# Experts of a mixture layer in steps of 512 columns, with weight units of 2048-byte rows

## The chip, the cores and the metric

The kernel runs on one core of a Trainium2 chip. The metric is the device time of one execution in microseconds; lower is better. Engines are named as the profile names them: PE is TensorE, DVE VectorE, ACT ScalarE, POOL GpSimd, SP the engine that issues most DMAs.

## The reference

Two decoder layers over 256 tokens of width 1024, all in float32. Each has a token mixer (three kinds of attention) and a channel mixer: dense in layer 0, eight experts with the best two per token in layer 1. Only the experts matter here:

```python
def _swiglu(u, w_gate, w_up, w_down):
    hid = jax.nn.silu(jnp.einsum('bsd,df->bsf', u, w_gate)) * jnp.einsum('bsd,df->bsf', u, w_up)
    return jnp.einsum('bsf,fd->bsd', hid, w_down)
...
    y = combine[..., 0:1] * _swiglu(u, w_gate[0], w_up[0], w_down[0]).astype(jnp.float32)
    for e in range(1, N_EXPERTS):
        y = y + combine[..., e:e + 1] * _swiglu(u, w_gate[e], w_up[e], w_down[e]).astype(jnp.float32)
```

An expert has 2816 FFN columns, so gate, up and down hold 34.6 MB together.

## The kernel before

**Units.** Weights come from HBM in units of 1 MB, [128, 2048] in float32, into nine slots of the tile `raw`. Products are kept exact by a split into two float32r parts: ACT copies a landed unit into `w_high` (`high`, L611 to L616), DVE subtracts it from `raw` into `w_low` (`low`, L957 to L960), and PE forms three products for each pair of tiles (`three`, L1466 to L1470). `w_high` and `w_low` have three places each, so `high` of unit n waits until PE has used unit n-3. The semaphores `landed[slot]`, `high_done`, `low_done` and `used` count units.

**An expert.** For each expert the rows of at most 128 tokens are gathered (`turn_x`, eight transposes, L1784, of what POOL gathered at L590). The work runs in 11 steps of 256 FFN columns. A step is two gate/up units (rows 0 to 511 and 512 to 1023 of the weights; 256 columns of gate and 256 of up side by side, so each DMA row has 1024 bytes) of 12 matmuls each into one PSUM bank, then `silu` (ACT L809), `mul` (DVE L1257), two transposes of `hidden` (`turn`, L1707), the split `hid` of what they give (ACT L813, DVE L1262), and a down unit (4096-byte rows, 12 matmuls). PE does the down unit of the step before between a step's gate/up units and its transposes. Results are scaled at L923 and added to a table in HBM by a scatter (POOL, L594). `place_slots` computes rows and gates of the next expert. In all an expert is 33 units, 22 gate/up and 11 down.

**Order of the loads.** SP issues them in program order, and each waits for a count of `low_done`, which tells that its slot has been split. Slots 0 and 1 (`FIRST`) hold step 0, slot 2 (`LAST`) the last down unit, and slots 3 to 8 form a ring (`RING_A`, `RING_B`). `expert` (L425) issues units 2 to 7, then the last down unit and the next expert's slots 0 and 1, with needs of `base + 1` and `base + 2`, and then the ring's other steps, each five units back:

```python
                two_steps(gate, up, down, 0, base, 7)
                down_unit(down, LAST, STEPS - 1, base + 2)
                if not last:
                    first_units(moe_w_gate[0, 1:][e], moe_w_up[0, 1:][e], base + FFN_UNITS,
                                lambda k: base + (k + 1))
                with sp.Fori(1, PAIRS) as it:
                    two_steps(gate, up, down, it, base, 5)
```

Across experts all engines loop with `Fori`, on PE with two inner loops over steps (`middle`).

Of the kernel before, what the change touches and what calls it, by code (L numbers as in the profile page):

```python
# [19 lines left out]
F32 = mybir.dt.float32  # L20
# [7 lines left out]
P = 128  # L28
# [7 lines left out]
def hybrid_trunk(nc, x, mix_norm, w_in, forget_bias, head_norm, w_out, ffn_norm,  # L36
# [27 lines left out]
    SPLITS = 3  # L64

# [6 lines left out]
    with ctx:  # L72
# [86 lines left out]
        ffn.close()  # L159

# [118 lines left out]

        NORMED = [2, 6, 8, 10, 14, 16, 18]  # L280

        def mix_landed(layer, i):

            if i >= MIX_UNITS:
                s = (*FIRST, RING_A[0])[i - MIX_UNITS]
                return s, (at_dense, at_moe)[layer][s] + 32
            s = MIX_SLOTS[i % 8]
            return s, at_mix[layer][s] + 16 * (i // 8 + 1)
# [59 lines left out]
        def _(sp):  # L348
# [75 lines left out]

            def expert(e, base, last):  # L425
                gate, up, down = moe_w_gate[0, e], moe_w_up[0, e], moe_w_down[0, e]
                two_steps(gate, up, down, 0, base, 7)


                down_unit(down, LAST, STEPS - 1, base + 2)  # L430
                if not last:
                    first_units(moe_w_gate[0, 1:][e], moe_w_up[0, 1:][e], base + FFN_UNITS,
                                lambda k: base + (k + 1))
                with sp.Fori(1, PAIRS) as it:
                    two_steps(gate, up, down, it, base, 5)

            def experts(base):
                first_units(moe_w_gate[0, 0], moe_w_up[0, 0], base, lambda k: base + k - 7)
                with sp.Fori(0, EXPERTS - 1) as e:
                    expert(e, base + e * FFN_UNITS, False)  # L440
                expert(EXPERTS - 1, base + (EXPERTS - 1) * FFN_UNITS, True)
# [168 lines left out]
        def _(act):  # L610
# [252 lines left out]
            def experts(number):  # L863
# [10 lines left out]
                def opening_next(n, base, need):  # L874

                    silu(1, base + (FFN_UNITS - 1), STEPS + (n + 1) * STEPS)
                    high(RING_A[1], need(RING_A[1], 1), base + (FFN_UNITS + 3), split0)
                    hid(1, STEPS + (n + 1) * STEPS)
                    high(RING_A[2], need(RING_A[2], 1), base + (FFN_UNITS + 4), (split0 + 1) % SPLITS)

                def expert(e, n, base, last):
                    def need(s, t, n=n):
                        each = 16 if s in (LAST, 5, 8) else 32
                        per = 1 if s < 3 else PAIRS
                        return (n * per + t) * each + at_moe[s]

                    first_step = STEPS + n * STEPS
                    number_, count = base + 3 * (STEPS - 1) - 1, first_step + STEPS - 1
                    pairs(base, first_step, 1, need, split0)
                    if last:  # L890
                        high(LAST, need(LAST, 1), base + (FFN_UNITS - 1), (split0 + 2) % SPLITS)
                        silu(1, number_, count)
                        act.wait_ge(take_turned, number + 1)
                        act.activation(give[:, :], bank(6)[:, 0:S], ACT.Copy).then_inc(give_done, 1)
                        hid(1, count)
# [7 lines left out]
                        return  # L903

                    def following(i):
                        slot = (*FIRST, RING_A[0])[i]
                        high(slot, need(slot, 1, n + 1), base + (FFN_UNITS + (-1, 0, 2)[i]), (split0 + (2, 0, 2)[i]) % SPLITS)

                    following(0)
                    silu(1, number_, count)  # L910
                    split_x(n + 1)
                    following(1)
                    hid(1, count)
                    high(LAST, need(LAST, 1), base + (FFN_UNITS + 1), (split0 + 1) % SPLITS)
                    following(2)
                    opening_next(n, base, lambda s, t: need(s, t, n + 1))
                    act.wait_ge(slots_known, n + 2)
                    for half in range(2):
                        if half == 0:
                            act.wait_ge(y_half_out, n + 1)  # L920
                        else:
                            act.wait_ge(used, base + (FFN_UNITS + 2))
                        act.activation(x_rows[:, half * HALF:(half + 1) * HALF], bank(4 + half), ACT.Copy,  # L923
                                       scale=y_gate[:, 0:1]).then_inc(y_ready, 1)

                n0 = number * EXPERTS
                if number:

                    for i, slot in enumerate((*FIRST, RING_A[0])):
                        per = 1 if slot < 3 else PAIRS  # L930
                        high(slot, (n0 * per + 1) * 32 + at_moe[slot], unit0 + i, (split0 + i) % SPLITS)
                split_x(n0)

                def need0(s, t):
                    each = 16 if s in (LAST, 5, 8) else 32
                    per = 1 if s < 3 else PAIRS
                    return (n0 * per + t) * each + at_moe[s]

                opening(unit0, unit0, STEPS + n0 * STEPS, 1, need0, split0)
                with act.Fori(0, EXPERTS - 1) as e:  # L940
                    expert(e, e + n0, unit0 + e * FFN_UNITS, False)
                expert(EXPERTS - 1, n0 + EXPERTS - 1, unit0 + (EXPERTS - 1) * FFN_UNITS, True)
# [13 lines left out]
        def _(dve):  # L956
# [377 lines left out]
            def experts(number):  # L1334
# [44 lines left out]

                def expert(e, n, base, last):  # L1380
                    first_step = STEPS + n * STEPS
# [3 lines left out]
                    for it in range(PAIRS - 1):  # L1385
                        two(base, first_step, it, 1, split0)
                        if it == 2 and not last:
                            slots_of(e + 1, n + 1)
                    step(base + 3 * (STEPS - 2) - 1, first_step + STEPS - 2, RING_B, 1, split0)
                    count = first_step + STEPS - 1  # L1390
                    if last:
                        low(LAST, base + (FFN_UNITS - 1), (split0 + 2) % SPLITS)
                        mul(1, count)
                        hid(1, count)
# [9 lines left out]
                    low(FIRST[0], base + (FFN_UNITS - 1), (split0 + 2) % SPLITS)  # L1404
                    mul(1, count)
                    low_x(n + 1)
                    low(FIRST[1], base + FFN_UNITS, split0)
                    hid(1, count)
                    low(LAST, base + (FFN_UNITS + 1), (split0 + 1) % SPLITS)
                    low(RING_A[0], base + (FFN_UNITS + 2), (split0 + 2) % SPLITS)  # L1410
                    opening(base + FFN_UNITS, first_step + STEPS, 1, split0)

                if number:

                    chain(dve.tensor_scalar(rank[:, :, :], rank[:, :, :], -float(slots), None, ALU.add))
                    for i, slot in enumerate((*FIRST, RING_A[0])):
                        low(slot, unit0 + i, (split0 + i) % SPLITS)
# [8 lines left out]
                opening(unit0, STEPS + n0 * STEPS, 1, split0)  # L1426
                slots_of(0, n0)
                with dve.Fori(0, EXPERTS - 1) as e:
# [16 lines left out]
        def _(pe):  # L1445
# [317 lines left out]
            def experts(number):  # L1763
# [3 lines left out]
                _, gate_up_part, gate_up, down, turn = channel(1, split0)  # L1767
# [36 lines left out]
                def opening(base, first_step):  # L1804

                    turn(first_step)
                    gate_up(2, base + 2)

                def opened(base, first_step):

                    down(4, base + 4, first_step, True, False)
                    turn(first_step + 1)

                def middle(base, first_step, j0, j1):

                    with pe.Fori(j0, j1) as j:
                        number_ = base + j * 3 - 1
                        gate_up(2, number_)
                        down(4, number_ + 2, first_step + j - 1, False, False)
                        turn(first_step + j)  # L1820

                def expert(n, base, last):
                    first_step = STEPS + n * STEPS
                    middle(base, first_step, 2, 6)
                    if not last:
                        place_slots(n + 1)
                    else:
                        turn_take()
                    middle(base, first_step, 6, STEPS - 1)
                    number_ = base + 3 * (STEPS - 1) - 1  # L1830
                    gate_up(2, number_)
                    if not last:
                        turn_x(n + 1)
                    down(4, number_ + 2, first_step + (STEPS - 2), False, False)
                    turn(first_step + (STEPS - 1))
                    if not last:
                        pe.wait_ge(x_high_done, n * 2 + 4)
                        pe.wait_ge(x_low_done, n * 2 + 4)
                        gate_up_part(0, 2, base + (FFN_UNITS - 1))
                        gate_up_part(1, 0, base + FFN_UNITS)  # L1840
                        down(1, base + (FFN_UNITS + 1), first_step + (STEPS - 1), False, True)
                        opening(base + FFN_UNITS, first_step + STEPS)
# [55 lines left out]
```

## Time and profile before

| what | value |
|---|---|
| median of 3 runs | 1300.48 us (1298.68 to 1300.73) |
| profiled execution | 1301.83 us |
| its span | 1300.1 us |
| mean granted clock of TensorE | 0.987 |
| PE, DVE, ACT busy | 96%, 75%, 63% of the span |
| HBM read | 354.49 MB |

The span runs from the first to the last instruction. The slices of the page cut it into 40 parts of 32.5 us. The first 15 hold layer 0 and the mixer of layer 1, the experts run from about 507 to 1285 us. PE's busy time counts a pipelined matmul to its modelled end, so 96% is not its peak.

### The profile page before, as it was taken

Reading aid. Unit: us, or ns where it says so; the run is one execution under the profiler, and the core shown is the slowest. Engines: PE = TensorE matmul, PEld = TensorE weight load, DVE = VectorE, ACT = ScalarE, POOL = GpSimd, SP = SyncE. Lnnn points to the kernel's source line nnn. Section 1 sums busy time; section 2 is a strip of 40 time slices with the busy share of each in tenths; the row PEclk is TensorE's granted clock in tenths of the full one; section 3 lists DMA queues with packets and bytes.
Section 4 is the critical chain, followed back from the end, with each engine's and each line's share of the span. In section 5 each row is a group of like instructions: output and inputs, shape, how many; then the busy total and the mean of one; then the engine's idle time right before and its main releaser. Section 6 shows DMA issues by size and latency. Waiting matters only on the chain.

```text
span 1300.1 us, 18404 instructions
## 1 busy us (share of the span) xinstructions
PE 1248.1 (96%) x6242; PEld 1041.8 (80%) x6242; DVE 969.6 (75%) x945; ACT 813.6 (63%) x789; POOL 96.0 (7%) x126
## 2 busy tenths in 40 slices
PE   8998999999899989999999999999999999999995
PEld 7997778888689978888787787788787787787884
DVE  5756655544554567989889889889889889889885
ACT  4375343444346545777777677777677677677773
POOL 5100100000110102000000000000000000000000
PEclk9999999999999989999999999999999999999998
DMA  9732255567454326999999999999999999999991
GB/s 323 261 114 97 76 173 190 194 191 248 154 166 130 98 81 241 367 367 340 355 369 368 354 370 368 354 371 368 354 371 368 354 371 368 354 371 368 360 365 73
DMA packets 269034, 362.88 MB, mean 279 GB/s; under 512 B 12100, under 2 KB 231236, under 8 KB 268996
## 3 DMA queue, kind: packets, MB, share of 16 engines
q1 hardware_dynamic: 264820, 347.19, 79.3%
q0 software_dynamic: 4176, 15.21, 3.9%
q8 instruction: 22, 0.36, 0.1%
q14 instruction: 16, 0.13, 0.0%
HBM read 354.49 MB, written 7.86 MB: 279 GB/s over the span
## 4 chain that ended last, share of the span: by engine, by line
PE 52%; SPq 27%; DMA 6%; DVE 5%; issue 4%; ACT 4%; POOL 0%; ACTq 0%; DVEq 0%; POOLq 0%
SPq L382 20%; PE psum L1468 15%; PE psum L1470 15%; PE psum L1469 15%; SPq L388 7%; DMA raw<-in_moe_w_up 5%; ACT w_high L616 2%; DVE w_low L959 2%; PE psum L1707 1%; PE psum L1495 1%; PE psum L1598 1%; DMA gain<-in_mix_norm 1%; PE psum L1451 1%; DVE rows L970 0%; PE psum L1787 0%
## 5 line engine op out<-in xcount | busy, mean ns | idle before, releaser
L959 DVE TENSOR_TENSOR w_low<-raw,w_high 128x2048 fp32r<-128x2048 f32 x329 | 754.4, 2294 | 192.1 <-ACT w_high L616 187.5
L616 ACT ACTIVATE w_high<-raw 128x2048 fp32r<-128x2048 f32 x329 | 630.1, 1916 | 170.1 <-PE psum L1470 100.0
L1468 PE MATMUL psum<-w_high,act_high 128*128 128x512 f32 x1008 | 407.1, 404 | 5.9 <-DVE act_low L977 3.3
L1470 PE MATMUL psum<-w_high,act_low 128*128 128x512 f32 x1008 | 396.0, 393 | 0.0
L1469 PE MATMUL psum<-w_low,act_high 128*128 128x512 f32 x1008 | 395.7, 393 | 0.0
L1468 PEld LDWEIGHTS psum<-w_high,act_high 128*128 128x128 f32 x1008 | 190.9, 189 | 51.1 <-issue 5.9
L1470 PEld LDWEIGHTS psum<-w_high,act_low 128*128 128x128 f32 x1008 | 190.8, 189 | 41.5
L1469 PEld LDWEIGHTS psum<-w_low,act_high 128*128 128x128 f32 x1008 | 191.3, 190 | 36.5
L1468 PE MATMUL psum<-w_high,hid_high 128*128 128x512 f32 x440 | 172.2, 391 | 2.5 <-DVE hid_low L1262 2.5
L1470 PE MATMUL psum<-w_high,hid_low 128*128 128x512 f32 x440 | 171.7, 390 | 0.0
L1469 PE MATMUL psum<-w_low,hid_high 128*128 128x512 f32 x440 | 171.3, 389 | 0.0
L1468 PEld LDWEIGHTS psum<-w_high,hid_high 128*128 128x128 f32 x440 | 82.6, 188 | 20.8 <-issue 4.1
L809 ACT ACTIVATE gated<-psum 128x256 f32<-128x256 f32 (+1 forms) x99 | 40.2, 406 | 90.1 <-PE psum L1470 90.1
L1470 PEld LDWEIGHTS psum<-w_high,hid_low 128*128 128x128 f32 x440 | 82.6, 188 | 17.3
L1469 PEld LDWEIGHTS psum<-w_low,hid_high 128*128 128x128 f32 x440 | 82.6, 188 | 16.7
L813 ACT ACTIVATE hid_high<-psum 128x256 fp32r<-128x256 f32 (+1 forms) x99 | 40.3, 407 | 78.9 <-PE psum L1707 78.9
L1468 PE MATMUL psum<-act_high,w_high 128*128 128x256 f32 x256 | 73.9, 289 | 0.0
L1470 PE MATMUL psum<-act_high,w_low 128*128 128x256 f32 x256 | 72.4, 283 | 0.0
L1469 PE MATMUL psum<-act_low,w_high 128*128 128x256 f32 x256 | 72.4, 283 | 0.0
L1262 DVE TENSOR_TENSOR hid_low<-psum,hid_high 128x256 fp32r<-128x256 f32 (+1 forms) x99 | 44.4, 449 | 22.4 <-ACT hid_high L813 22.4
L1257 DVE TENSOR_TENSOR hidden<-gated,psum 128x256 f32<-128x256 f32 (+1 forms) x99 | 44.1, 445 | 22.7 <-ACT gated L809 22.7
L1707 PE MATMUL psum<-ident,hidden 128*128 128x128 f32 x220 | 40.8, 275 | 9.4 <-DVE hidden L1257 9.4
(224 smaller groups left out, 868.8 us busy)
## 6 DMA issues: line engine op xcount, KB each, us to landing
raw<-in_moe_w_gate SPq DMA_DIRECT2D x176, 512.0 KB, 9.4
raw<-in_moe_w_up SPq DMA_DIRECT2D x176, 512.0 KB, 9.6
raw<-in_moe_w_down SPq DMA_DIRECT2D x88, 1024.0 KB, 10.2
raw<-in_w_in SPq DMA_DIRECT2D x24, 1024.0 KB, 8.9
raw<-in_dense_w_gate SPq DMA_DIRECT2D x22, 512.0 KB, 4.0
raw<-in_dense_w_up SPq DMA_DIRECT2D x22, 512.0 KB, 5.0
raw<-in_dense_w_down SPq DMA_DIRECT2D x11, 1024.0 KB, 4.9
raw<-in_w_out SPq DMA_DIRECT2D x8, 1024.0 KB, 5.3
```

The costliest lines, as they stand in the source:

```text
L382: sp.dma_start(raw_view(s, 4)[:, :, c0:c0 + 256], src).then_inc(landed[s], 16)
L388: sp.dma_start(raw_view(s, 2), src).then_inc(landed[s], 16)
L616: act.activation(w_high[:, split, :], raw[:, slot, :], ACT.Copy).then_inc(high_done, 1)
L809: act.activation(gated[:, 0:blocks, :], psum[:, 0:blocks, 0:256], ACT.Silu).then_inc(activated, 1)
L813: act.activation(hid_high[:, :, 0:blocks * P], bank(2)[:, 0:2 * blocks * P] .rearrange("p (c s) -> p c s", c=2), ACT.Copy).then_inc(hid_hi ...
L959: dve.tensor_tensor(w_low[:, split, :], raw[:, slot, :], w_high[:, split, :].bitcast(F32), ALU.subtract).then_inc(low_done, 1)
L1257: dve.tensor_tensor(hidden[:, 0:blocks, :], gated[:, 0:blocks, :], psum[:, 0:blocks, 256:512], ALU.mult).then_inc(hidden_done, 1)
L1262: dve.tensor_tensor(hid_low[:, :, 0:blocks * P], bank(2)[:, 0:2 * blocks * P].rearrange("p (c s) -> p c s", c=2), hid_high[:, :, 0:blocks ...
L1468: pe.matmul(dst, lhs_high, rhs_high, start=first, stop=False)
L1469: pe.matmul(dst, lhs_high, rhs_low, start=False, stop=False)
L1470: return pe.matmul(dst, lhs_low, rhs_high, start=False, stop=last)
L1707: ins = pe.transpose(bank(2)[:, d0:d0 + P], hidden[:, t, c * P:(c + 1) * P], ident[:, :])
```

## The change

Within an expert, step 0 keeps its form (256 columns; gate and up side by side in slots 0 and 1), and the other 2560 columns become five wide steps of 512. A wide step has six units: gate rows 0 to 511, gate rows 512 to 1023, a down unit, up rows 0 to 511, up rows 512 to 1023, a down unit. A gate or up unit holds 512 columns of one matrix, fetched by one DMA with rows of 2048 bytes. Gate goes to PSUM bank 0, up to bank 7; `silu`, `mul` and `hid` work on 512 columns, and one turn has four transposes. The two down units in a step are those of the step before. All steps are written out instead of looped; the loop over experts stays. The order of the loads changes with their needs. Dense layer and mixers stay as they are.

```diff
+            def wide_unit(w, i, j, k0, need):
+                sp.wait_ge(low_done, need)
+                s, _ = moe_unit(i)
+                c0 = 256 + 512 * (j - 1)
+                src = w.rearrange("(k p) f -> p k f", p=P)[:, k0:k0 + 4, c0:c0 + 512]
+                sp.dma_start(raw_view(s, 4), src).then_inc(landed[s], 16)
+
+            def opening_units(gate, up, down, base, back):
+                for c, (w, k0) in enumerate(((gate, 0), (gate, 4), (up, 0), (up, 4))):
+                    wide_unit(w, 2 + c, 1, k0, base - back[c])
+                down_unit(down, moe_unit(6)[0], 0, base - back[4])
+
             def expert(e, base, last):
...
-                two_steps(gate, up, down, 0, base, 7)
-                down_unit(down, LAST, STEPS - 1, base + 2)
+                for j in range(2, WIDE + 1):
+                    b = wide(j)
+                    back = (2, 4, 3, 5, 6, 7) if j == 2 else [b + c - 5 for c in range(6)]
+                    wide_unit(gate, b, j, 0, base + back[0])
+                    wide_unit(gate, b + 1, j, 4, base + back[1])
+                    down_unit(down, moe_unit(b + 2)[0], 2 * (j - 1) - 1, base + back[2])
+                    wide_unit(up, b + 3, j, 0, base + back[3])
+                    wide_unit(up, b + 4, j, 4, base + back[4])
+                    down_unit(down, moe_unit(b + 5)[0], 2 * (j - 1), base + back[5])
+                    if j < 4 and not last:
+                        gate_up_unit(moe_w_gate[0, 1:][e], moe_w_up[0, 1:][e], FIRST[j - 2], 0, 4 * (j - 2), base + 2)
+                    if j == 4:
+                        down_unit(down, LAST, STEPS - 2, base + 2)
+                down_unit(down, WIDE_SLOTS[0], STEPS - 1, base + (wide(WIDE) + 1))
                 if not last:
-                    first_units(moe_w_gate[0, 1:][e], moe_w_up[0, 1:][e], base + FFN_UNITS,
-                                lambda k: base + (k + 1))
-                with sp.Fori(1, PAIRS) as it:
-                    two_steps(gate, up, down, it, base, 5)
+                    opening_units(moe_w_gate[0, 1:][e], moe_w_up[0, 1:][e], moe_w_down[0, 1:][e], base + FFN_UNITS,
+                                  (5, 6, 4, 3, 2))
```

`WIDE` is 5, `wide(j)` is 7 + 6 (j - 2), the first unit of wide step j; units b to b + 5 lie in slots 3 to 8, units 2 to 6 in slots 5, 4, 6, 7, 8. DVE's order in a wide step, and PE's:

```diff
+                    for j in range(2, WIDE + 1):
+                        b = wide(j)
+                        for i in (b + 3, b + 4, b + 5):
+                            wide_low(n, base, i)
+                        if j < WIDE:
+                            wide_low(n, base, b + 6)
...
+                        wide_mul(512, bank(7), base + (b + 5), step0 + j)
+                        if j < WIDE:
+                            wide_low(n, base, b + 7)
+                            wide_hid(512, step0 + j)
+                            wide_low(n, base, b + 8)
...
+                        columns(0, 0, split_of(b), base + b)
+                        columns(0, 1, split_of(b + 1), base + (b + 1))
+                        down(0, split_of(b + 2), base + (b + 2), step0 + (j - 1), False, False)
+                        columns(7, 0, split_of(b + 3), base + (b + 3))
+                        columns(7, 1, split_of(b + 4), base + (b + 4))
+                        if j == WIDE and not last:
+                            turn_x(n + 1)
+                        down(2, split_of(b + 5), base + (b + 5), step0 + (j - 1), False, False)
+                        turn(4, step0 + j)
```

## Rows read from the trace of the kernel before

**Rows 1.** The page, 40 slices: busy tenths of the DMA engines, GB/s.

```profile
DMA  9732255567454326999999999999999999999991
GB/s 323 261 114 97 76 173 190 194 191 248 154 166 130 98 81 241 367 367 340 355 369 368 354 370 368 354 371 368 354 371 368 354 371 368 354 371 368 360 365 73
```

**Rows 2.** Source view of L1787: min/median/max ns, first and last start in us.

```profile
L1787 PE MATMUL psum<-ident,x_rows x56: 270/272/273, 596.4 to 1184.0; 128*128 128x128 f32 x56
```

**Rows 3.** Timeline, 540 to 560 us, of PE, DVE, SP: start, us, instruction.

```profile
545.19 0.39 PE L1468 MATMUL psum<-w_high,hid_high 128*128 128x512 f32 x1
547.92 0.38 PE L1707 MATMUL psum<-ident,hidden 128*128 128x128 f32 x2
556.33 0.38 PE L1707 MATMUL psum<-ident,hidden 128*128 128x128 f32 x2
557.14 0.48 PE L1468 MATMUL psum<-w_high,act_high 128*128 128x512 f32 x1
544.62 2.29 DVE L959 TENSOR_TENSOR w_low<-raw,w_high 128x2048 fp32r<-128x2048 f32 x1 [0.17 <-ACT w_high L616]
547.17 0.37 SPq L382 DMA_DIRECT2D raw<-in_moe_w_gate  x1
```

**Rows 4.** Windows: length, busy us by engine, PE clock, DMA share, GB/s.

```profile
24.00:42.00 18.00, 18.00 (x92) 14.26 (x91) 11.55 (x13) 7.00 (x6) 0.00 (x0) 1.00 1.10 348
46.00:52.00 6.00, 6.00 (x53) 6.00 (x52) 5.63 (x11) 2.40 (x2) 0.00 (x0) 1.00 1.05 386
722.00:724.00 2.00, 1.01 (x5) 0.51 (x3) 2.00 (x2) 1.46 (x1) 0.00 (x0) 1.00 1.03 412
716.00:719.00 3.00, 3.00 (x15) 2.46 (x14) 2.76 (x3) 0.58 (x1) 0.00 (x0) 1.00 1.04 237
10.00:14.00 4.00, 4.00 (x24) 4.00 (x23) 2.24 (x3) 3.02 (x4) 3.50 (x8) 0.59 1.05 402
```

**Rows 5.** Windows of expert 0 and of one later period.

```profile
507.00:596.00 89.00, 88.63 (x410) 73.28 (x409) 78.37 (x70) 63.62 (x51) 2.35 (x1) 1.00 1.06 359
694.00:792.00 98.00, 96.14 (x435) 77.65 (x433) 85.10 (x65) 72.17 (x60) 4.76 (x2) 1.00 1.08 364
```

**Rows 6.** ACT's waits, 596 to 1184 us, then 507 to 596: us, times, longest.

```profile
ACT w_high L616 <- DMA raw<-in_moe_w_up: 57.7, 48, 3.1
...
ACT w_high L616 <- PE psum L1470: 9.7, 11, 2.3
```

**Rows 7.** Timeline, 719 to 725 us, of ACT, DVE, PE (in brackets: idle before).

```profile
719.61 1.92 ACT L616 ACTIVATE w_high<-raw 128x2048 fp32r<-128x2048 f32 x1 [3.03 <-DMA raw<-in_moe_w_up]
723.77 0.42 DVE L1257 TENSOR_TENSOR hidden<-gated,psum 128x256 f32<-128x256 f32 x1
724.24 0.44 PE L1707 MATMUL psum<-ident,hidden 128*128 128x128 f32 x2 [1.23 <-DVE hidden L1257]
```

**Rows 8.** Lines by form, 600 to 1250 us: busy us, mean ns, idle before.

```profile
L1367 DVE TENSOR_TENSOR act_low<-psum,act_high 128x512 fp32r<-128x512 f32 x12 | 7.7, 683 | 0.0
L871 ACT ACTIVATE act_high<-psum 128x512 fp32r<-128x512 f32 x12 | 6.5, 595 | 0.3
```

**Rows 9.** Timeline of DVE at the start of expert 0: `low` of unit 3.

```profile
514.03 2.29 DVE L959 TENSOR_TENSOR w_low<-raw,w_high 128x2048 fp32r<-128x2048 f32 x1
```

**Rows 10.** Tile view of raw, 372 to 398 us: four units of `w_out`, issued singly.

```profile
DMA to landing us min/median/max: 4.9/5.0/5.3
```

**Rows 11.** Timeline of PE at the end of the last expert.

```profile
1280.31 0.38 PE L1707 MATMUL psum<-ident,hidden 128*128 128x128 f32 x2
1281.71 0.47 PE L1468 MATMUL psum<-w_high,hid_high 128*128 128x512 f32 x1 [1.02 <-DVE hid_low L1262]
```

**Rows 12.** Page, queues (packets, MB, share); waits of the run (us, times, longest).

```profile
q8 instruction: 22, 0.36, 0.1%
...
PEld psum L1468 <- issue: 10.0, 25, 1.7
```

**Rows 13.** The page, DMA issues: count, KB each, median us to landing.

```profile
raw<-in_moe_w_gate SPq DMA_DIRECT2D x176, 512.0 KB, 9.4
```

## What the change should do

> **What bounds the kernel now.** I read the slices of the page first: before 500 us the DMA engines are busy some half of the time, from slice 17 on nine tenths or more at 340 to 370 GB/s [rows 1]. The diff touches only that second part, the eight experts, so I asked how long an expert lasts. The eight transposes of `turn_x` run once per expert; of seven sets the first transpose of all starts at 596.4 and the last of all at 1184.0, 0.8 behind its own set's first, so six periods take 586.8 us, 97.8 us each [rows 2]. Two resources compete for it.
>
> TensorE: a down unit of 12 matmuls takes 2.73 us (545.19 to 547.92, 0.2275 each), a step of three units and two transposes 8.41 us (547.92 to 556.33) [rows 3]. An expert is 11 steps (92.5), the slot matmuls (0.68 more than a bare turn, which lasts 0.13 to the next matmul) and `turn_x` (0.8): 94.0 us. The later experts are 3.8 us slower, expert 0 is not: TensorE is busy 88.63 of its 89 us [rows 5].
>
> DMA: in stretches that hold one kind of unit only, the engines move 348 GB/s with 1024-byte rows, 386 with 2048 (`w_out` units), 412 with 4096 (down units) [rows 4]. Per unit of 1.049 MB that is 3.01, 2.71 and 2.55 us. Now 22 x 3.01 + 11 x 2.55 = 94.3 us; the remaining 3.5 of the 97.8 are the gather and the scatter that Pool sends into the same engines (2.3 of it the scatter: 237 GB/s for some 4 us where 348 would flow [rows 4], and its own half MB). The DMA share in an expert is 1.08, between the 1.03 and 1.10 of those full stretches [rows 4, 5]. And ScalarE waits for landings in the later experts (57.7 us over six periods), in expert 0 only for TensorE [rows 6]. So **DMA bounds periods 1 to 6 by 3.8 us over TensorE**. How it reaches TensorE is seen at 719.6: a unit lands late, `high` 1.92, `low` 2.29, then `mul`, which stands behind that `low` on VectorE, and the transposes wait 1.23 us for it [rows 7].
>
> **The change, part by part.** I number the units of an expert by their place in `low_done`: -2, -1 (slots 0 and 1), 0, 1 (last two downs of the expert ahead), 2 to 30; x(n) is TensorE's start of unit n.
>
> Wide rows. Of 22 gate/up units 20 get 2048-byte rows: 20 x (3.01 - 2.71) = 6.0 us less DMA work, 97.8 to 91.8 per expert. I take 2.71 because it was measured with the engines' queues full and lies where packets of 1024 and 4096 bytes put it; the extreme on the cheap side is that of an isolated unit stream (2.60, the 403 GB/s of the 10 to 14 us stretch [rows 4]), on the dear side 3.01, no gain at all.
>
> Here a rule of the Trainium skill speaks against the change: "DMA: Bandwidth & Descriptors", section "Specifications", gives about 358 GB/s per core as the limit of HBM, by which a wide unit would cost an estimated 2.93. The stretches at 386 and 412 GB/s speak against it here (one core runs).
>
> Engines. The count of matmuls and of hidden transposes (22) is the same. Six turns replace eleven: one of two and five of four transposes. A bare step's turn costs 0.23 over the 36 matmuls, two more transposes 0.22: 0.2 + 5 x 0.46 against 11 x 0.23, nothing. `silu`, `hid` and `mul` of 512 columns cost what `act_high` and `act_low` of that shape do, 0.60 and 0.68, against 0.38 and 0.42 [rows 8]: 6 sets instead of 11, some 1.5 us less on VectorE per expert, which is not the bound. TensorE's floor remains 94.1. I followed ScalarE and VectorE through a wide step: `low` of unit b+6 ends 1.3 us before the transposes can start, then `mul` 0.68: 0.5 us are left; after the turn `hid` delays the `high` of b+8, 0.5 us are left as well. At a landing in time nothing new stalls. Ahead of expert 0 one unit less lies ready (seven, not eight), which costs nothing: unit 7 is wanted five units behind unit 2, 14 us, and lands in 5.0 [rows 10]. In later experts the boundary gets two downs between the last gate/up and the small turn, so a wait of that turn goes.
>
> The order of loads, which is where the gain is given back. Before, slots 0, 1 and 2 of the next round are filled right at the start of an expert, while the ring waits for slots. After, they come behind steps 2, 3 and 4. The ring has a hole at the boundary: unit 6 is issued once unit 30 is split, unit 7 only at `low` of unit 1 (`base+2`), unit 8 only at that of unit 3 (`base+4`), as slot 4 holds unit 3. Those are four and two units of TensorE's time, with one unit of DMA work between them and nothing else queued on SP. From unit 8 on the queue never empties until unit 25 has landed, so the distance is a sum:
> - `low` of unit 3 ends 1.3 us before x(3): `high` starts 0.3 after x(1), and 0.04 + 1.92 + 2.29 follow; x(3) is 5.8 after x(1). (0.8 in expert 0 [rows 9].) SP issues 0.2 later, as it does now [rows 3], and a unit of 2048-byte rows on idle engines takes 5.0 us to land [rows 10]: unit 8 lands at x(3) + 3.9.
> - Behind it: downs 9, 12, 15, 18, 21, 24 (6 x 2.55 = 15.3), wide units up to 25 (11 x 2.71 = 29.8), slots 0 and 1, which keep 1024-byte rows (6.0), slot 2 (2.55), gather and scatter (3.5): 57.2. Unit 25 lands at x(3) + 61.1.
> - Landing to `high` 0.1, `high` 1.92, `low` 2.33, `mul` 0.68, the transposes 0.1 later and 0.4 long: x(25) = x(3) + 66.6. TensorE alone would need 22 x 2.73 + 4 x 0.46 + 0.68 = 62.6.
> - From x(25) units land no slower than TensorE takes them, so the rest is its floor: 11 x 2.73 + 0.46 + 0.8 + 0.2 = 31.5 to the next x(3).
>
> **Period: 66.6 + 31.5 = 98.1 us**, against 97.8. DMA work is 91.8 of it, 6 us are idle, about 3 ahead of each of units 7 and 8. Ends: 96.9 with 2.60 per wide unit; 99.3 if `mul` and `hid` slip by the margin of 0.5 in two steps.
>
> The whole. Expert 0: `low` of unit 3 ends at 514.03 + 2.29 = 516.3 [rows 9], unit 8 lands at 521.5, unit 25 (no scatter yet, -2.3) at 576.4, x(25) = 581.9; with x(3) 0.8 behind that `low`, at 517.1, the floor would be 579.7, so expert 0 loses 2.2 which it doesn't lose now. Six periods: 1170.5. To x(3) of the last expert 1202.0. It has no slots 0 and 1 to fill, 6.0 less DMA work, and is TensorE's: 62.6 + 0.5 (its steps are 8.5 now), then six units and the exposed end. There the transposes at 1280.31 are followed by matmuls at 1281.71 after `hid_high` and `hid_low` [rows 11]; with 512 columns and two more transposes 2.1 instead of 1.4. 1265.1 + 16.4 + 2.1 = 1283.6, two downs 5.5: 1289.1, against 1284.5 now (1281.71 + 12 x 0.2275 and 0.1), so 4.6 us more. What follows is unchanged. The profiled execution took 1301.83 (span 1300.1), 1.35 above the median of the runs; 1300.5 + 4.6 = **1305**, and with the ends of the period, 6 x (-1.2 to +1.2), 1298 to 1312.
>
> Programs written out. TensorE's loop over experts grows from 204 matmuls and transposes to 432. If the longer body no longer stays on the chip, each return of the loop fetches it again. Nothing in the trace shows a body that long. Its ends: nothing (fetched ahead) and the 9.4 us that a DMA behind the full queue takes to land [rows 13], at seven returns. I take nothing, the nearer row: 22 blocks of code were fetched in this run, 0.36 MB, while the weight loads of L1468 waited 10.0 us for issue in all, 1.7 at most [rows 12]. The Trainium skill ("Runtime: NRT & Kernel Launch", "Instruction fetch mechanics") gives PE a store of 128 KiB, in which this body would fit.
>
> **The rivals.**
> - B: TensorE becomes the bound. The hole costs nothing since the backlog carries over it (a faster issue, a shorter way from issue to landing, a scatter that falls into it), and the period is 94.1. For it: expert 0 holds this pace, and DMA work of 91.8 fits. Against: the gates leave DMA no backlog at unit 7. x(25) of expert 0 at 579.7, six periods 1144.3, the rest (134.2) as above: span 1278.5, time **1279**.
> - C: half way: lands sooner than I sum, period 95 to 97: 1286 to 1298.
> - D, slower: wide rows move no faster than 1024-byte ones behind a full queue. Then each wide unit costs 3.01, the chain grows by 11 x 0.3 = 3.3 in seven experts: **1328**. It decides from about 2.80 per wide unit on (11 x 0.09 x 7 = 7 us, 1312). For it: rows of `w_out` are packed otherwise than an expert's; against: 386 lies between 348 and 412 as the packet sizes do. That the change doesn't form 2048-byte rows would look the same.
> - E, slower: the fetch of the longer loop, some 2 us in seven returns: **1319**.
>
> **How the numbers follow.** Mine 0.55, B 0.20, C 0.10, D 0.08, E 0.07. The likeliest gives 1305, own range 1298 to 1312. The range of 8 in 10 takes in B and C and leaves out D and E: 1278 to 1315. Measurements tell 0.2% (2.6 us) from no change, so the lines lie at 1297.9 and 1303.1. Faster: B, C and 0.04 of mine, 0.34. Same: 0.15 of mine. Slower: 0.36 of mine, D and E, 0.51.
>
> **What would show it.** The distance of the `turn_x` sets: 98.1 (94.1 for B, 101.4 for D). DMA's share over an expert down from 1.08 to about 1.0, with two dips of some 3 us just behind each boundary, at landings of units 7 and 8. GB/s above 370 between them, and 386 in stretches of wide units. A wait of the transposes for `hidden` of 2 to 4 us in all ahead of units 19 and 25, none at the boundary; in expert 0 too. The end: 2.1 us between last transposes and downs. I am wrong if ScalarE hardly waits for landings (then B), if wide stretches stay at 348 GB/s (D), or if TensorE waits right at the loop's return for issue (E).

## The result and the profile after

The changed kernel takes 1312.65 us (median of 4 runs, 1311.15 to 1317.11) against 1300.61 us for the kernel before: a ratio of 1.0101, 95% interval 1.0074 to 1.0127. It is **slower by 1.0%**, clear of the interval. The profiled execution took 1312.24 us with a span of 1310.5, 10.4 more than before.

The page of the changed kernel, against [rows 1]: the busy tenths of DMA and the GB/s now show a dent in each expert, between values near 400. A row not shown before is TensorE's granted clock.

```profile
PEclk9999999999899989999989999989999989999998
DMA  9732255557452226998998998998998998998991
GB/s 324 253 114 100 80 193 187 181 182 252 143 175 83 97 81 235 385 399 297 379 398 299 375 397 316 374 397 303 372 396 324 371 396 304 372 395 328 378 397 47
```

The rate did rise, and it isn't kept up. The source view of the `turn_x` transposes, which is L1951 now, against [rows 2]:

```profile
L1951 PE MATMUL psum<-ident,x_rows x56: 271/273/273, 595.0 to 1189.4; 128*128 128x128 f32 x56
```

Less the 0.8 us within the last set, six periods take 593.6 us, 98.9 each (before 97.8). A period is the time from one set to the next, so one expert. One by one they are 99.8, 98.3, 99.7, 97.9, 100.0 and 97.9: three near 98.05, where 98.1 was forecast, and three 1.8 us longer.

Windows of the changed kernel around one boundary, then of stretches at full queue, then of one period, against [rows 4, 5]. Columns: length, busy us of PE, PEld (TensorE's weight loads), DVE, ACT and POOL, PE clock, DMA share, GB/s.

```profile
704.00:708.00 4.00, 4.00 (x19) 3.30 (x18) 3.63 (x3) 2.89 (x3) 0.00 (x0) 1.00 0.18 16
708.00:711.00 3.00, 3.00 (x16) 2.46 (x15) 2.84 (x2) 2.20 (x2) 0.00 (x0) 1.00 0.87 328
711.00:713.00 2.00, 2.00 (x10) 1.66 (x9) 1.31 (x3) 2.00 (x4) 0.00 (x0) 1.00 0.22 16
...
732.00:738.00 6.00, 6.00 (x28) 4.95 (x27) 4.59 (x3) 4.06 (x3) 0.00 (x0) 1.00 1.06 387
741.00:747.00 6.00, 6.00 (x30) 5.00 (x29) 5.62 (x4) 4.41 (x4) 0.00 (x0) 1.00 1.06 394
...
694.00:792.00 98.00, 94.33 (x433) 77.45 (x431) 83.74 (x54) 70.42 (x50) 5.51 (x2) 1.00 0.98 357
```

This is the hole. For 4 us and again for 2 us the engines move 16 GB/s; between them lies unit 7 alone. SP's timeline shows why: nothing is issued from 693.85 on until unit 7 at 706.29, and unit 8, the second of the pair in that row, not before 711.7.

```profile
693.85 0.37 SPq L419 DMA_DIRECT2D raw<-in_moe_w_down  x1
706.29 5.79 SPq L461 DMA_DIRECT2D raw<-in_moe_w_gate  x2
712.33 0.37 SPq L419 DMA_DIRECT2D raw<-in_moe_w_down  x1
```

The two idle stretches stand where the forecast had them, ahead of units 7 and 8; it gave some 3 us to each. Once the queue is full, wide units run at 387 GB/s, as the `w_out` units did (386), and mixed with down units at 394. Over a period the share falls from 1.08 to 0.98 and the rate from 364 to 357 GB/s.

Where TensorE pays is read from its timeline: first its start of unit 3 in this expert, then the transposes ahead of units 19 and 25 (the ends of wide steps 3 and 4), and unit 25 itself. In brackets is its idle time.

```profile
712.80 0.39 PE L1599 MATMUL psum<-w_high,act_high 128*128 128x512 f32 x1
...
759.72 0.66 PE L1930 MATMUL psum<-ident,hidden 128*128 128x128 f32 x4 [1.96 <-DVE hidden L1474]
...
779.01 0.66 PE L1930 MATMUL psum<-ident,hidden 128*128 128x128 f32 x4 [1.62 <-DVE hidden L1474]
779.42 0.47 PE L1599 MATMUL psum<-w_high,act_high 128*128 128x512 f32 x1
```

It is the chain of [rows 7] with four transposes: a unit lands late, and `high`, `low` and `mul` follow. ScalarE's row for unit 25 (774.12) and VectorE's `mul` (778.27):

```profile
774.12 1.92 ACT L669 ACTIVATE w_high<-raw 128x2048 fp32r<-128x2048 f32 x1 [2.92 <-DMA raw<-in_moe_w_gate]
...
778.27 0.68 DVE L1474 TENSOR_TENSOR hidden<-gated,psum 128x512 f32<-128x512 f32 x1
```

Unit 25 starts at 779.42, unit 3 started at 712.80, so x(25) - x(3) is **66.6 us, as forecast**; in the other two short periods it is 66.2.

The three long periods have something that the forecast had no term for. Windows of 7 us in the changed kernel: behind the wait of 1.97 us at 660.0, behind its like two and four experts later, and, in the last row, behind the wait at 759.7.

```profile
660.00:667.00 7.00, 6.99 (x22) 5.93 (x23) 5.24 (x6) 2.40 (x2) 0.25 (x1) 0.51 1.05 395
858.00:865.00 7.00, 6.99 (x22) 5.93 (x23) 5.25 (x6) 2.40 (x2) 0.23 (x1) 0.51 1.05 395
1056.00:1063.00 7.00, 7.00 (x22) 5.94 (x23) 5.17 (x6) 2.40 (x2) 0.35 (x1) 0.51 1.05 396
...
759.00:766.00 7.00, 6.28 (x33) 5.40 (x34) 6.17 (x9) 4.77 (x4) 0.00 (x0) 1.00 1.05 392
```

At a clock of 0.51, so at 1.2 of 2.4 GHz, 22 matmuls lie in 7 us, against 33 in the last row. TensorE's timeline shows it in the distance of single matmuls, 0.42 us (0.23 elsewhere). The last two rows are the start of the down unit behind units 19 and 20, in this expert and in the next:

```profile
660.01 1.00 PE L1930 MATMUL psum<-ident,hidden 128*128 128x128 f32 x4 [1.97 <-DVE hidden L1474]
...
663.37 0.63 PE L1599 MATMUL psum<-w_high,act_high 128*128 128x512 f32 x1
663.79 0.63 PE L1600 MATMUL psum<-w_low,act_high 128*128 128x512 f32 x1
...
669.86 0.39 PE L1599 MATMUL psum<-w_high,hid_high 128*128 128x512 f32 x1
...
766.35 0.39 PE L1599 MATMUL psum<-w_high,hid_high 128*128 128x512 f32 x1
```

From the transposes to that down unit it is 9.85 us (660.01 to 669.86) against 6.63 (759.72 to 766.35), so the lower clock costs 3.2 us. The period grows by only 1.8, because in those experts the wait ahead of unit 25 (1.3 to 1.6 us in the short periods) is gone: TensorE gets there later than its weights.

### The profile page after: what moved, and what is told of

Its sections match the earlier page's. It is cut to its first block, busy times and chain, and to the rows that moved or that the text cites. A ratio compares the mean times of both kernels' runs of the same rounds, so it can differ in the third digit from the quotient of the medians.

```text
span 1310.5 us, 17144 instructions
## 1 busy us (share of the span) xinstructions
PE 1247.6 (95%) x6242; PEld 1050.9 (80%) x6242; DVE 959.9 (73%) x865; ACT 803.0 (61%) x709; POOL 95.4 (7%) x126
## 4 chain that ended last, share of the span: by engine, by line
PE 67%; DMA 14%; DVE 7%; ACT 5%; issue 3%; SPq 2%; POOL 0%; DVEq 0%; POOLq 0%; ACTq 0%
PE psum L1599 20%; PE psum L1601 20%; PE psum L1600 20%; DMA raw<-in_moe_w_gate 14%; ACT w_high L669 4%; DVE w_low L1043 3%; SPq L413 2%; PE psum L1930 1%; PE psum L1626 1%; PE psum L1729 1%; DVE hidden L1474 1%; DMA gain<-in_mix_norm 1%; PE psum L1582 1%; DVE rows L1054 0%; PE psum L1951 0%
## 5 line engine op out<-in xcount | busy, mean ns | idle before, releaser
L940 ACT ACTIVATE hid_high<-psum 128x512 fp32r<-128x512 f32 (+1 forms) x48 | 26.9, 560 | 39.2 <-PE psum L1930 39.2
L1930 PE MATMUL psum<-ident,hidden 128*128 128x128 f32 x176 | 29.1, 286 | 21.3 <-DVE hidden L1474 21.1
L1599 PEld LDWEIGHTS psum<-act_high,w_high 128*128 128x128 f32 x256 | 49.0, 191 | 0.4
L1600 PEld LDWEIGHTS psum<-act_low,w_high 128*128 128x128 f32 x256 | 49.0, 191 | 0.2
L1601 PEld LDWEIGHTS psum<-act_high,w_low 128*128 128x128 f32 x256 | 49.0, 191 | 0.0
```

The costliest lines, as they stand in the source:

```text
L940: act.activation(hid_high_row[:, 0:width], bank(2)[:, 0:width], ACT.Copy).then_inc(hid_high_done, 1)
L1599: pe.matmul(dst, lhs_high, rhs_high, start=first, stop=False)
L1600: pe.matmul(dst, lhs_high, rhs_low, start=False, stop=False)
L1601: return pe.matmul(dst, lhs_low, rhs_high, start=False, stop=last)
L1930: ins = pe.transpose(bank(2)[:, cs], hidden_row[:, cs], ident[:, :])
```

## The experiments

Two theories stood for the lost gain. One is that of the prediction: the new order of the loads leaves DMA idle at an expert's boundary, and from unit 8 to unit 25 the time is the sum of the loads. The other is that the wide steps themselves (512-column operations, written-out code) hold the engines up. A third question came with the result: the 5.8 us of span beyond the forecast, and whether the clock explains them.

### Fill the hole (e1)

Slots 0, 1 and 2 are loaded at the start of an expert, ahead of unit 7.

```diff
+                a, b_, c_ = (1, 2, 2) if first else (-1, 0, 1)
+                if not last:
+                    gate_up_unit(moe_w_gate[0, 1:][e], moe_w_up[0, 1:][e], FIRST[0], 0, 0, base + a)
+                    gate_up_unit(moe_w_gate[0, 1:][e], moe_w_up[0, 1:][e], FIRST[1], 0, 4, base + b_)
+                down_unit(down, LAST, STEPS - 2, base + c_)
                 for j in range(2, WIDE + 1):
...
-                    if j < 4 and not last:
-                        gate_up_unit(moe_w_gate[0, 1:][e], moe_w_up[0, 1:][e], FIRST[j - 2], 0, 4 * (j - 2), base + 2)
-                    if j == 4:
-                        down_unit(down, LAST, STEPS - 2, base + 2)
...
-                with sp.Fori(0, EXPERTS - 1) as e:
+                expert(0, base, False, True)
+                with sp.Fori(1, EXPERTS - 1) as e:
```

> The changed kernel with one edit in SP's order: slots 0, 1 of the next expert and slot 2 are loaded at the start of an expert (needs base-1, base, base+1; for expert 0 base+1, base+2, base+2), where its ring has nothing to issue, instead of behind wide steps 2, 3 and 4. Theory (the hole in the order of the loads costs the gain): the sum from unit 8 to unit 25 loses 8.6 us of DMA work, 58 us against TensorE's floor of 62.6, so the period falls from 98.1 to 94.1-94.6, the waits of the transposes ahead of units 19 and 25 go, and the time is 1279 to 1284 us, faster than both kernels. Rival (wide steps themselves stall the engines: mul and hid of 512 columns, or the written-out loop): order doesn't matter, the period stays at 98 and the time at 1308 to 1313.

Measured: 1278.93 us, ratio 0.9836 (0.9818 to 0.9853), **faster than both kernels**. The transposes' view and a window of one period in e1:

```profile
L1953 PE MATMUL psum<-ident,x_rows x56: 270/272/273, 591.1 to 1156.1; 128*128 128x128 f32 x56
```

```profile
685.00:779.00 94.00, 94.00 (x434) 77.92 (x433) 83.74 (x55) 70.73 (x49) 5.56 (x2) 1.00 1.04 379
```

The period is (1156.1 - 0.8 - 591.1) / 6 = 94.0 us. TensorE is busy 94.00 of 94.00 us, ScalarE waits for no landing in six periods, and the full clock holds over them. The wide steps cost nothing of their own. DMA's share of 1.04 (1.03 to 1.10 in full stretches [rows 4]) says that it is nearly full as well.

### Rows of 1024 bytes, in either order (e2, e5)

```diff
-                sp.dma_start(raw_view(s, 4), src).then_inc(landed[s], 16)
+                for h in (0, 256):
+                    sp.dma_start(raw_view(s, 4)[:, :, h:h + 256], src[:, :, h:h + 256]).then_inc(landed[s], 16)
```

The counts of `landed` are raised to match. e2 is the changed kernel with this, e5 is e1 with it.

> The changed kernel, but each gate or up unit of 512 columns is fetched by two DMAs of 256 columns, so with 1024-byte rows; order, needs and compute stay. Theory (between units 8 and 25 the time is the sum of the loads): 11 wide units cost 3.01 instead of 2.71 us, the undisturbed period grows by 3.3 us to 101.4, time 1312.65 + 7 x 3.3 = 1336, 1332 to 1342 with more or fewer stretches at the lower clock. Rival (the hole's length alone sets the loss, row width is hidden): no change, 1309 to 1316.

Measured for e2: 1343.53 us, ratio 1.0325 (1.0306 to 1.0343), a period of (1215.3 - 0.8 - 599.0) / 6 = 102.6. Its transposes, and the windows of the experts as a whole:

```profile
L1954 PE MATMUL psum<-ident,x_rows x56: 271/272/273, 599.0 to 1215.3; 128*128 128x128 f32 x56
```

```profile
507.00:1320.00 813.00, 772.19 (x3427) 633.24 (x3426) 667.69 (x432) 558.36 (x386) 26.94 (x16) 0.97 1.01 342
```

The direction and most of the size are the theory's (1336), and the rival (no change) falls; the time lies 1.5 us above the range. TensorE's waits in these periods are longer (3.2 us at most), and it runs at 1.2 GHz once in each, 0.97 on average over the experts. Yet the lower clock isn't what the theory lacks here. The `high` of unit 25 still waits for its landing, and unit 25 starts 5.3 us behind that `high`, as in the changed kernel (774.12 to 779.42):

```profile
785.50 1.92 ACT L672 ACTIVATE w_high<-raw 128x2048 fp32r<-128x2048 f32 x1 [1.37 <-DMA raw<-in_moe_w_gate]
...
790.81 0.47 PE L1602 MATMUL psum<-w_high,act_high 128*128 128x512 f32 x1
```

So the loads still set the time: x(25) - x(3) is 70.6 to 71.4 in the six periods, some 4.5 more than the 66.2 to 66.6 of the short ones, where 3.3 was forecast. What makes them that much dearer is open.

> The kernel of e1 (slots 0, 1, 2 loaded in the hole) with its wide units fetched as in e2, by two DMAs with 1024-byte rows. Theory (DMA work is what bounds once the hole is filled): 22 x 3.01 + 11 x 2.55 + 3.5 = 97.8 us per expert, as in the kernel before, so a period of 97.8 to 98.3 and a time of 1299 to 1306 us, within 0.4% of before; then wide steps by themselves cost nothing and 2048-byte rows are worth 3.8 us per expert where the order is right. Rival (wide steps save or cost time on the engines): period below 97 or above 99.

Measured for e5: 1303.88 us, ratio 1.0026 (1.0015 to 1.0037), a period of 97.7:

```profile
L1956 PE MATMUL psum<-ident,x_rows x56: 270/272/273, 591.4 to 1178.3; 128*128 128x128 f32 x56
```

With the hole filled and old rows the experts are what they were before the change, 97.7 against 97.8: DMA work bounds both. That closes a square of two by two, all in wide steps:

| period, us (time, us) | 1024-byte rows | 2048-byte rows |
|---|---|---|
| order of the change | 102.6 (1343.5) | 98.9 (1312.65) |
| hole filled | 97.7 (1303.9) | 94.0 (1278.9) |

The rows are worth 3.7 us per expert in either order, the order 4.9 with either rows. The change brought the first and paid the second. That the differences are equal doesn't mean that they have one cause. In the order of the change the rows shorten the loads between units 8 and 25, less what the lower clock costs in three of the six periods; with the hole filled they take 6.0 us of DMA work away, and TensorE stops the gain at 94.0.

e2 and e5 halve the row and double the number of DMAs at once, as the kernel before had both. The two are not separated. In e5 the DMA share over a period is 1.08, at 364 GB/s, so the engines are as full as before:

```profile
692.00:790.00 98.00, 96.26 (x437) 77.37 (x436) 84.13 (x55) 70.61 (x49) 5.53 (x2) 1.00 1.08 364
```

### Which load has to move (e4, e7)

e4 moves only slot 2 (between units 7 and 8), e7 only slots 0 and 1 (as in e1).

```diff
                     wide_unit(gate, b, j, 0, base + back[0])
+                    if j == 2:
+                        down_unit(down, LAST, STEPS - 2, base + 2)
                     wide_unit(gate, b + 1, j, 4, base + back[1])
...
-                    if j == 4:
-                        down_unit(down, LAST, STEPS - 2, base + 2)
```

> The changed kernel with only the load of slot 2 (one down unit, 2.55 us) moved from behind wide step 4 to between units 7 and 8. Theory (sum of loads from unit 8 to 25): that sum loses 2.55 us, x(25) = x(3) + 64.0, period 95.5, the wait ahead of unit 25 about 1 us; time 1312.65 - 7 x 2.2 - about 5 for the clock = 1290 to 1297. Rival (idle DMA ahead of units 7 and 8 can't be made good by one unit, or the stall at unit 19 by slot 1 takes over, 96.4): 1298 to 1304.

Measured for e4: 1302.63 us, ratio 1.0012 (1.0002 to 1.0022). Three periods with a fall of the clock are 98.2 to 98.4, the undisturbed ones 96.3 to 96.8, so the rival's numbers (96.4 and 1298 to 1304) hold and mine (95.5, 1290 to 1297) don't. The only waits between 739 and 785 us, ahead of units 13 and 19, say it:

```profile
739.73 0.66 PE L1930 MATMUL psum<-ident,hidden 128*128 128x128 f32 x4 [0.42 <-DVE hidden L1474]
758.70 0.66 PE L1930 MATMUL psum<-ident,hidden 128*128 128x128 f32 x4 [1.97 <-DVE hidden L1474]
```

The wait ahead of unit 25 is gone, that ahead of unit 19 (758.7) is what it was, since only slots 0 and 1 stand ahead of it. I had worked out the sum at one unit only.

> The changed kernel with the loads of slots 0 and 1 (6.0 us of DMA work) moved into the hole as in e1, slot 2 left behind wide step 4. Theory (sum of loads from unit 8 to 25): 66.6 - 6.0 = 60.6 is below TensorE's 62.3, so the period is TensorE's 94.0 and the time that of e1, 1279 to 1281 us. Rival (all three have to move, as slot 2 stands right ahead of unit 25): a wait of 1 to 2 us ahead of unit 25 remains, period 95 to 96, 1285 to 1292.

Measured for e7: 1281.26 us, ratio 0.9846 (0.9829 to 0.9862), period 94.0; TensorE waits for nothing between 591 and 1180 us. So 6 us of DMA work moved out of the stretch from unit 8 to 25 are enough (66.6 - 6.0 = 60.6, below TensorE's 62.3 in e1). Moving 2.55 is not: 64.0 is above it, and nothing is taken from the stretch up to unit 19.

```profile
L1954 PE MATMUL psum<-ident,x_rows x56: 270/272/273, 593.1 to 1158.1; 128*128 128x128 f32 x56
```

### TensorE's clock (e3, e6)

Small matmuls, whose results nobody reads (`keep_warm`), are put where TensorE would idle.

```diff
                         down(2, split_of(b + 5), base + (b + 5), step0 + (j - 1), False, False)
+                        if j in (3, 4) and not last:
+                            keep_warm(12, 1)
                         turn(4, step0 + j)
```

> The changed kernel with 12 small matmuls of TensorE (1.3 us) ahead of the wait for hidden at the turns of wide steps 3 and 4, where it idles about 2 us per turn; nothing else. Theory (the excess of 5.5 us over the forecast is TensorE's clock, at half speed for 6.8 us in three places behind such a wait, 1.8 us each): no stretch at 1.2 GHz in the experts, six periods of 98.0 to 98.2, time 1307 us. Rival (the clock falls for another reason, or the long periods have another cause): three periods of 99.8 remain, 1312 to 1314; if the small matmuls delay the transposes, longer still.

Measured for e3: 1320.74 us, ratio 1.0148 (1.0130 to 1.0167), six periods near 99.8. The clock did what the theory says, the time did not, for a plain reason:

```profile
662.55 2.84 PE L1729 MATMUL psum<-ones 128*128 128x128 f32 x24
665.23 0.60 PE L1930 MATMUL psum<-ident,hidden 128*128 128x128 f32 x4
```

Each of the 12 calls on float32 data is two records, 24 in all and 2.84 us, longer than the idle time to be filled: `mul` ended at 664.6 and the transposes began at 665.2. So e3 says that the clock stays up, and nothing on what that is worth. e6 has six calls.

> e3 with half as many small matmuls. In e3 the 12 calls ran as 24 of 0.118 us, 2.84 us, longer than the idle time of 2.0 us they were to fill. Six calls take 1.4 us and fit. Theory (clock): no stretch at 1.2 GHz within the experts and six undisturbed periods of 98.0 to 98.3, time 1307 us against 1312.65. Rival (the lower clock is not what makes the three long periods): 1311 us or more.

Measured for e6: 1309.52 us, ratio 1.0064 (1.0047 to 1.0081), with no fall of the clock in the experts:

```profile
507.00:1290.00 783.00, 772.94 (x3612) 640.70 (x3612) 665.70 (x432) 558.94 (x387) 39.85 (x16) 1.00 0.97 355
```

Five of its periods are 98.0 to 98.3, none of those is long. The first is 99.3, at full clock, because of another wait, ahead of unit 13:

```profile
643.10 0.66 PE L1930 MATMUL psum<-ident,hidden 128*128 128x128 f32 x4 [1.10 <-DVE hidden L1474]
```

In the changed kernel that wait is 0.16 us, and its first long period is like the others: x(25) - x(3) is 68.1, 68.0 and 68.3 in the three. So the lower clock makes all three long; why the unit lands late in e6's first period is open. In all its six periods are 3.5 us shorter than the changed kernel's (590.1 against 593.6), and its median 3.1. The calls themselves cost some 0.2 per period. 1307 was too low by 2.5.

## Why the prediction was right or wrong

It gave 1305 us and slower as the likeliest; measured is 1312.65, 12.0 us above the kernel before where 4.6 were forecast. That is within the range of 8 in 10 (1278 to 1315), but 0.65 above the own range of the likeliest (1298 to 1312). So sign and mechanism held, and the forecast loss was less than half of the measured one. The time alone would fit the border to rival D as well (1312 at 2.80 per wide unit); the rate of the wide units decides against it.

- **What bounds the kernel: right.** e5 with DMA work of 97.8 has a period of 97.7.
- **Price of the rows: right.** 2.71 us per wide unit: 387 GB/s in the full queue. e2 grows by 3.7 us per period, and by some 4.5 against the short ones, where 3.3 was worked out. With the hole filled the rows bring as much (e5 to e1) and then TensorE ends it. Rival D falls. The Trainium skill ("DMA: Bandwidth & Descriptors", "Specifications") gives some 358 GB/s per core, which is 716 divided by two cores. It doesn't bind this single core: e1 moves 379 GB/s over a whole period.
- **The hole: right**, by e1 and by the changed kernel's windows at 16 GB/s; the sum from unit 3 to 25 gave 66.6 and the trace 66.6 and 66.2. Rival B's 1279 us, for an order that costs nothing, is what filling the hole gives (e1, 1278.93). One term inside the sum was too high: 2.3 for the scatter. In expert 0, which has none, unit 25 lands 55.7 us behind unit 8, in the short periods 56.8 to 57.0, so it costs some 1.2.
- **Engines: right.** TensorE's floor of 94.1 is 94.0, with no waits in e1 (62.3 and 31.7, where 62.6 and 31.5 were added up).
- **Programs written out: right to take nothing.** The queue view of the changed kernel from 620 to 1200 us lists no instruction queue:

```profile
q1 hardware_dynamic: 92445, 204.05, 94.8%
q0 software_dynamic: 1728, 6.29, 4.1%
```

  So no code was fetched while TensorE's loop of 432 matmuls and transposes repeated, and rival E falls. The Trainium skill ("Runtime: NRT & Kernel Launch", "Instruction fetch mechanics") gives PE 128 KiB for its instructions; the trace agrees that this body fits.
- **The period taken as 98.1 six times: wrong**, and this is most of the miss. The step "from x(25) units land no slower than TensorE takes them, so the rest is its floor", and the floor inside the sum, priced each matmul at 2.4 GHz, as it is in every period of the kernel before (1.00 in [rows 5]). I had forecast waits of TensorE of up to 2 us, longer than its 1.23 before [rows 7], and never asked what the clock does behind them. Six periods took 593.6 instead of 588.6: 5.0 of the 5.8 us by which the span (1310.5) misses the forecast of 1304.7. That their mean, 98.9, lies within the stated ends (96.9 to 99.3) is luck: the upper end stood for slips of `mul` and `hid`.
- **Expert 0**: x(25) - x(3) is 65.6 against 64.8, but x(3) came 1.4 us sooner, so x(25) came 0.6 sooner than forecast. The last expert's x(25) - x(3) is 63.6 against 63.1. Together no miss.
- **The end**: 2.1 forecast, 2.6 measured.

```profile
1286.74 0.60 PE L1930 MATMUL psum<-ident,hidden 128*128 128x128 f32 x4
1289.35 0.47 PE L1599 MATMUL psum<-w_high,hid_high 128*128 128x512 f32 x1 [2.01 <-DVE hid_low L1478]
```

  `hid_low` stood behind `low` of the last unit on VectorE (1286.31 to 1288.60). I added durations and left out what is queued ahead.
- The rest between 12.0 in the medians and 10.4 in the spans is the profiled executions' distance to their medians.

## What to carry to other kernels

When a transfer gets cheaper, write the gate of every load beside the unit that opens it, and look for the stretch in which nothing may be issued; loads that have a free slot belong there. Where a queue, once refilled, never empties up to a late consumer, the time between is the sum of all loads between, so a prefetch for later put inside it is paid in full, down to what the consumer needs by itself; work the sum out for each consumer, not only for the last. And where a change makes TensorE wait longer than it did, price the matmuls behind the wait at the lower clock too.

## What was unexpected of the hardware

- Behind a wait of 1.97 us TensorE's granted clock fell to 1.2 GHz for some 7 us in three of the experts, and behind waits of the same length at 759.7, 957.6 and 1155.6 it didn't. Keeping the engine busy in these gaps (e3, e6) kept it at 2.4 GHz. The Trainium skill ("TensorE: Matmul & The Clock Gate", "Part 1: The HAM clock gate") says that the clock follows how busy the engine has been; the trace agrees, in that no fall is left where the gaps are filled. Why one of two equal waits is followed by a fall and the other not, these runs don't show.
- A fall of the clock is partly free: 3.2 us of slower matmuls cost 1.8, since the next wait for weights (1.3 to 1.6) went.
- `keep_warm(12)`, twelve calls of a 128x128 matmul on float32, took 2.84 us, 0.118 per record and two records per call.
